# Six dense products of a two-block network as seven block products in place of eight

**Profile.** One profiled execution on the slowest core, in us unless ns is written; L12 is line 12 of the kernel. 1 busy time (PEld: TensorE's weight loads), 2 busy tenths in 40 slices (PEclk: granted clock), 3 DMA queues, 4 the chain that ended last, 5 costly groups with the idle time before them and its releaser, 6 DMA issues. The chain is left out here.

```text
span 3527.3 us, 41424 instructions
## 1 busy us (share of the span) xinstructions
PE 3091.0 (88%) x16699; PEld 1699.1 (48%) x16699; DVE 1129.7 (32%) x2232; ACT 803.1 (23%) x1696; POOL 385.4 (11%) x378
## 2 busy tenths in 40 slices
PE   8998998877766898869767749999999999999999
PEld 4446973322222446433222226555655546656785
DVE  2435643200001105440000042365632213366531
ACT  1411251100001104210000033335421103345310
POOL 0015510200001000111000011200001101210020
PEclk9999999988988999989889879999999999999999
DMA  6431514899997632259999942121021023121221
GB/s 211 167 134 63 210 59 163 343 427 408 413 413 304 228 137 62 73 214 422 402 417 418 419 160 57 47 47 49 1 72 48 26 87 84 48 47 49 72 72 60
DMA packets 172882, 628.98 MB, mean 178 GB/s; under 512 B 70126, under 2 KB 72588, under 8 KB 146704
## 3 DMA queue, kind: packets, MB, share of 16 engines
q1 hardware_dynamic: 146064, 471.46, 35.3%
q10 hardware_dynamic: 8064, 114.30, 7.8%
q0 software_dynamic: 18560, 40.50, 3.3%
HBM read 588.61 MB, written 64.95 MB: 185 GB/s over the span
## 5 line engine op out<-in xcount | busy, mean ns | idle before, releaser
L1582 PE MATMUL banks<-weight_ring,experts_xT 128*32 128x512 f32 (+1 forms) x2240 | 359.8, 603 | 27.1 <-DMA weight_ring<-in_moe_w 16.2
L1600 PE MATMUL banks<-weight_ring,experts_hT 128*32 128x512 f32 (+1 forms) x1216 | 257.9, 655 | 129.5 <-DMA weight_ring<-in_moe_w 127.6
L1582 PEld LDWEIGHTS banks<-weight_ring,experts_xT 128*32 128x32 f32 (+1 forms) x2240 | 106.8, 118 | 226.3 <-issue 218.2
L1600 PE MATMUL banks<-cols,experts_hT 128*32 128x512 f32 (+1 forms) x448 | 175.0, 662 | 41.4 <-DMA cols<-in_moe_w 41.4
L1600 PEld LDWEIGHTS banks<-weight_ring,experts_hT 128*32 128x32 f32 (+1 forms) x1216 | 72.6, 127 | 253.8 <-DMA weight_ring<-in_moe_w 141.8
L2867 ACT ACTIVATE rows<-banks,pairs_low 128x768 f32<-128x768 f32 (+1 forms) x160 | 130.3, 814 | 186.4 <-DVE pairs_low L2922 90.2
L679 PE MATMUL banks<-cols,weight_ring 128*128 128x512 f32 x384 | 171.0, 601 | 1.0 <-PEq L299 1.0
L2840 PE MATMUL banks<-token_cols,weight_ring 128*128 128x512 f32 (+1 forms) x384 | 169.9, 552 | 0.1
L1582 PE MATMUL banks<-cols,experts_xT 128*32 128x512 f32 (+1 forms) x640 | 169.3, 593 | 0.0
L1582 PE MATMUL banks<-experts_slot,experts_xT 128*32 128x512 f32 (+1 forms) x448 | 155.1, 593 | 2.1 <-issue 2.1
L1644 DVE COPY experts_y<-banks 128x512 f32<-128x512 f32 x32 | 22.1, 692 | 385.0 <-PE banks L1600 385.0
(11 more groups left out here) (480 smaller groups left out, 5109.8 us busy)
## 6 DMA issues: line engine op xcount, KB each, us to landing
weight_ring<-in_moe_w SPq DMA_DIRECT2D x96, 2048.0 KB, 22.6
weight_ring<-in_moe_w ACTq DMA_DIRECT2D x36, 2048.0 KB, 16.4
cols<-in_moe_w SPq DMA_DIRECT2D x22, 2048.0 KB, 23.4
experts_slot<-in_moe_w SPq DMA_DIRECT2D x20, 2048.0 KB, 23.8
cols<-in_moe_w ACTq DMA_DIRECT2D x18, 2048.0 KB, 15.8
weight_ring<-in_w_in SPq DMA_DIRECT2D x16, 2048.0 KB, 7.8
weight_ring<-in_w_ada SPq DMA_DIRECT2D x12, 2048.0 KB, 11.2
weight_ring<-in_a_w_in SPq DMA_DIRECT2D x8, 2048.0 KB, 11.5
```

The costliest lines, as they stand in the source:

```text
L1582: mm = pe.matmul(bank[a:a + n, :], self.xT[:, 4 * part + k, a:a + n], slots(r, part)[:, k, c:c + 512], start=part == k == 0, stop=part == ...
L1600: mm = pe.matmul(self.out[c][a:a + n, :], self.hT[:, f, a:a + n], slots(r, 2)[:, f, c * 512:c * 512 + 512], start=f == 0, stop=f == 3)
```

**Timings so far.**

| | before |
|---|---|
| time, median of 3 runs | 3527.77 us |
| time of the profiled execution | 3529.11 us |
| span of the profile | 3527.3 us |
| mean granted clock of TensorE | 0.945 |
| TensorE busy | 3091.0 us (88%) |
| VectorE busy | 1129.7 us (32%) |
| ScalarE busy | 803.1 us (23%) |
| GpSimd busy | 385.4 us (11%) |
| HBM read, written | 588.61 MB, 64.95 MB |

**Task.**

```python
def shared_kv(x, kv_w):
    kv = x @ kv_w                                   # keys and values: 512 x 1024 by 1024 x 2048
    ...
def differential_attention(x, keys, vals, w_q, lam_p, subln_w, w_out, lam_init):
    q = (x @ w_q)...                                # 512 x 1024 by 1024 x 1024
    ...
    return o.reshape(b, t, DA_WIDTH).astype(x.dtype) @ w_out
...
def _merge(a_att, b_att, a_z, b_z, g_a, g_b, w_o_a, w_o_b, w_out):
    ...
    return merged @ w_out                           # 512 tokens, in layer 0 also 256 of context
```

**Patch.** The six products are formed as `Quads`: the tokens, the inner dimension and the weights' columns are halved, VectorE forms four sums of token quarters (S1 to S4) and four of weight quarters (T1 to T4), TensorE forms products P1 to P7 of quarters, and ScalarE and VectorE combine them into the four corners of the result. Keys and queries use column quads (256 tokens wide), values and outputs row quads (512 columns of weights wide). The three key, value and query stages become one, `stage_diff_products`. Its four token sums are written over `K.H`; so the rows are stored to DRAM in the stage before, and loaded again in `stage_differential`. Both outputs use the new `stage_out`.

```diff
@@ stage_differential
             def _(sp):
+                K.load_rows(sp)
                 K.w.issue(sp, K.w.used + K.w.ring)
...
 def differential(K):
-    stage_to_cols(K, "diff_cols", K.H, K.HT, NT)
+    stage_to_cols(K, "diff_cols", K.H, K.HT, NT, first=K.keep_rows)
...
-                stage_gemm(K, "diff_k", with_cond("cols", 0), K.HT, NT, *copy_take(lambda u: KT[:, 4 * u[0] + u[2], :]))
-                stage_gemm(K, "diff_v", with_cond("rows", 2), K.HT, NT,
-                           *copy_take(lambda u: V[:, u[2], 512 * u[0]:512 * u[0] + 512]))
-
-                stage_gemm(K, "diff_q", with_cond("cols", 4), K.HT, NT,
-                           *copy_take(lambda u: K.OT[:, 4 * u[0] + u[2], :], 0.125))
+                tokens = TokenSums(K.HT[:, :, :], [flat_h[:, D * i:D * (i + 1)].rearrange("p (k n) -> p k n", k=4) for i in range(4)])
...
+                stage_diff_products(K, tokens, KT, V, K.OT, temps, row_temps)
...
-        stage_gemm(K, "diff_out", [("rows", KD, 512)] * 2, K.OT, NT, None, residual_take(K, K.H, stats),
-                   beside=expand_rpb(K, wide))
...
+        stage_out(K, "diff_out", tokens, 2, temps, tmp, lambda q, t, h: K.H[:, 2 * q + t, 512 * h:512 * h + 512], stats=stats,
+                  beside=expand_rpb(K, wide))
...
+class RowQuad:
+    def weights(self, slot, i, j):
+        return slot(self.groups[j], 2 * self.kt, 512)[:, i * self.kt:(i + 1) * self.kt, :]
+
+    def pair(self, n, k, w):
+        return self.tokens.block(n, k, self.j), w[:, k, :]
...
+def stage_out(K, name, tokens, nq, temps, tmp, rows, gate=None, stats=None, first=None, stores=(), beside=None):
...
+        @block.tensor
+        def _(pe):
+            F.pe_p1_p2(pe, 0)
+            F.pe_p1_p2(pe, 1)
+            for q in qq:
+                F.pe_p5(pe, q)
+                if q:
+                    F.pe_p4(pe, q - 1)
+                if q >= 2:
+                    F.pe_p1_p2(pe, q)
+                F.pe_p6(pe, q)
+                F.pe_p3(pe, q)
+                F.pe_p7(pe, q)
+            F.pe_p4(pe, nq - 1)
...
+        if gate:
+            @block.gpsimd
+            def _(pool):
+                pool.wait_ge(*K.rows_kept())
+                for q, i in order:
+                    pool.wait_ge(*V.at(f"m{q}_{i}"))
+                    d = rows(q, *corner[i])
+                    pool.tensor_tensor(d, d, place(q, i % 3), ALU.add).then_inc(*G(f"h{q}_{i}"))
...
+            tokens.make(dve, V, 1)
+            F.dve_t1(dve, 0)
+            tokens.make(dve, V, 2)
+            F.dve_t2(dve, 0)
+            tokens.make(dve, V, 4)
+            tokens.make(dve, V, 3)
+            F.dve_t3(dve, 0)
+            F.dve_t4(dve, 0)
...
+def stage_diff_products(K, tokens, KT, V_rows, Q, temps, row_temps):
...
+    quads = cols(KT, {0: 0, 2: 4})
+    quads += [RowQuad(4, 6, j, tokens, row_temps, lambda i, h, j=j: V_rows[:, 2 * j + i, 512 * h:512 * h + 512], 4) for j in range(2)]
+    quads += cols(Q, {8: 0, 10: 4}, 0.125)
...
+            for q in qq:
+                if q == 0:
+                    F.pe_p1_p2(pe, q)
+                    F.pe_p5(pe, q)
+                else:
+                    F.pe_p5(pe, q)
+                    F.pe_p4(pe, q - 1)
+                    F.pe_p1_p2(pe, q)
+                F.pe_p6(pe, q)
+                F.pe_p3(pe, q)
+                F.pe_p7(pe, q)
+                for j in cond_after.get(q, []):
+                    condition(j)
+            F.pe_p4(pe, N - 1)
...
+            dve.wait_ge(*K.rows_kept())
+            tokens.make(dve, V, 1)
+            F.dve_t1(dve, 0)
...
@@ second_layer
-    stage_products(K, f"mixer_out{l}", 2, units, stores=stores, first=load_gates)
+        stage_out(K, f"mixer_out{l}", tokens, nb, temps, tmp, rows,
+                  gate=lambda q, h: GB[:, (2 * q) // NT, 512 * h:512 * h + 512], first=load_gates, stores=stores)
```

More of the change, by code:

```diff
@@ L2488, in differential @@
         stage_to_cols(K, "diff_out_cols", O, K.OT, NT, scale=w[:, 0, :], shift=w[:, 1, :])
[L2489 to L2491 removed]
+    with nc.sbuf_tensor("rpb_wide", [HEADS * RPB_R, DEPTH, 127], F32) as wide, nc.sbuf_tensor("out_stats", [P, NT, 2, 6], F32) as stats, \
+            nc.sbuf_tensor("diff_out_temp", [P, 3 * 2048 + 6 * 512], F32) as more:
+        flat_ht = K.HT[:, :, :].rearrange("p a n -> p (a n)")
+        tokens = TokenSums(K.OT[:, :, :], [flat_ht[:, D * i:D * (i + 1)].rearrange("p (k n) -> p k n", k=4) for i in range(4)])
+        temps = [more[:, 2048 * i:2048 * (i + 1)].rearrange("p (k n) -> p k n", k=4) for i in range(3)]
+        tmp = [more[:, 6144 + 512 * i:6144 + 512 * (i + 1)] for i in range(6)]
+        stage_out(K, "diff_out", tokens, 2, temps, tmp, lambda q, t, h: K.H[:, 2 * q + t, 512 * h:512 * h + 512], stats=stats,
+                  beside=expand_rpb(K, wide))
 RING2 = 3
@@ L3086, in __init__, with quarter, make @@
         self.kt = X.shape[1] // 2
-    def make(self, dve, V):
+    def quarter(self, i, k):
         kt = self.kt
-        def quarter(i, k):
-            return self.X[:, k * kt:(k + 1) * kt, :].rearrange("p k (j h n) -> p h k j n", h=2, n=P)[:, i]
+        return self.X[:, k * kt:(k + 1) * kt, :].rearrange("p k (j h n) -> p h k j n", h=2, n=P)[:, i]
+    def make(self, dve, V, which, tag=""):
         s1, s2, s3, s4 = (s.rearrange("p k (j n) -> p k j n", n=P) for s in self.sums)
[L3096 to L3120, removed]
-class Quads:
[L3128 to L3133, removed]
+        if which == 1:
+            dve.tensor_tensor(s1, self.quarter(1, 0), self.quarter(1, 1), ALU.add).then_inc(*V(f"S1{tag}"))
+        elif which == 2:
+            dve.wait_ge(*V.at(f"S1{tag}"))
+            dve.tensor_tensor(s2, s1, self.quarter(0, 0), ALU.subtract).then_inc(*V(f"S2{tag}"))
+        elif which == 3:
+            dve.tensor_tensor(s3, self.quarter(0, 0), self.quarter(1, 0), ALU.subtract).then_inc(*V(f"S3{tag}"))
+        else:
+            dve.wait_ge(*V.at(f"S2{tag}"))
+            dve.tensor_tensor(s4, self.quarter(0, 1), s2, ALU.subtract).then_inc(*V(f"S4{tag}"))
@@ new lines, in summed, with halves, block @@
+    def summed(self, product):
+        return self.sums[{5: 0, 6: 1, 7: 2, 3: 3}[product]]
+    def halves(self, product, k, nb):
+        if product in (1, 2, 4):
+            return blocks(self.X[:, k if product == 1 else self.kt + k, :], product // 4, nb)
+        return blocked(self.summed(product)[:, k, :], nb)
+    def block(self, product, k, j):
+        if product in (1, 2, 4):
+            j = 2 * j + product // 4
+            return self.X[:, k if product == 1 else self.kt + k, j * P:(j + 1) * P]
+        return self.summed(product)[:, k, j * P:(j + 1) * P]
@@ new lines, with __init__, view @@
+class ColumnQuad:
+    def __init__(self, g, c, nb, tokens, temps, dst, width=512, scale=1.0, tag=""):
+        self.groups = (g,)
+        self.c, self.nb, self.tokens, self.temps, self.dst = c, nb, tokens, temps, dst
+        self.kt, self.width, self.scale, self.tag, self.maker = tokens.kt, width, scale, tag, None
+    def weights(self, slot, i, j):
+        c = self.c + j
+        return slot(self.groups[0], 2 * self.kt, self.width)[:, i * self.kt:(i + 1) * self.kt, c * P:(c + 1) * P]
+    def pair(self, n, k, w):
+        return w[:, k, :], self.tokens.halves(n, k, self.nb)
+    def view(self, bank):
+        return blocked(bank, self.nb)
@@ new lines, with __init__, weights, pair @@
+class RowQuad:
+    def __init__(self, ga, gb, j, tokens, temps, dst, maker, tag=""):
+        self.groups = (ga, gb)
+        self.j, self.tokens, self.temps, self.dst, self.maker = j, tokens, temps, dst, maker
+        self.kt, self.scale, self.tag = tokens.kt, 1.0, tag
+    def weights(self, slot, i, j):
+        return slot(self.groups[j], 2 * self.kt, 512)[:, i * self.kt:(i + 1) * self.kt, :]
+    def pair(self, n, k, w):
+        return self.tokens.block(n, k, self.j), w[:, k, :]
+    def view(self, bank):
+        return bank
@@ L3134, in steps, with __init__ @@
+class Quads:
+    def __init__(self, K, n0, quads, E, S, V, emptied=None):
+        self.K, self.n0, self.quads = K, n0, quads
         self.E, self.S, self.V = E, S, V
+        self.emptied = emptied or (lambda q: S.at(f"e21_{q}"))
+        self.seen = set()
     def bank(self, q, i):
[L3138 to L3145, removed]
@@ L3147, in weights, with maker, makes @@
-    def weights(self, q, i, j):
[L3149 to L3154, removed]
+        return self.quads[q].view(self.K.ps[3 * (q % 2) + i])
+    def maker(self, q):
+        m = self.quads[q].maker
+        return q if m is None else m
+    def makes(self, q):
+        return q < len(self.quads) and self.maker(q) == q
@@ L3156, in product, with slot, landed @@
+    def slot(self, g, k, width):
+        return self.K.w.slot(self.n0 + g, k, width)
+    def weights(self, q, i, j):
+        return self.quads[q].weights(self.slot, i, j)
+    def landed(self, eng, g):
+        if (eng, g) not in self.seen:
+            self.seen.add((eng, g))
```

(227 more changed lines are left out.)

98 lines of the change are left out of this document (43 added, 55 removed).

**Predicted.** The prediction took TensorE as the bound where the change acts. Its terms, 44.8 us from fewer products + 2 - 3 - 1 - 2, summed to about 41 us saved, giving 3487 us, range 3476 to 3503.

**After the run.** Run time went down by 1.1%.

The changed kernel took 3493.2 us, the median of 4 runs (3489.39 to 3494.26), beside 3524.8 us of the kernel before (4 runs, 3520.94 to 3531.97). The medians differ by 31.6 us, 0.9%; the ratio of the runs compared is 0.9891 with a 95% interval of 0.987 to 0.9913. The kernel is faster. The interval of the ratio stands for 31 to 46 us and its middle for 38, so the gain is known to some us only. The forecast was 3487 us (3476 to 3503).

What follows compares the result with a forecast made beforehand.

Steps and rivals of the forecast that it cites:

- the tail: End of the kernel: the tail now passes GpSimd, charged at 1 us.
- Sums hide behind TensorE's products: New VectorE sums, 1.28 or some 2.5 us, hide behind quarter products of 1.7 or 3.4 us, except at the first start.
- The strongest counter-case: Keys, values, queries: waits between quarter products lower the clock for half of roughly 145 us, adding some 73; slower 0.03.
- The first start: Start of the differential products: VectorE waits for a 2 MB store issued behind weight loads before overwriting rows; charged 3 us.
- Two hand-overs fewer: Keys, values and queries: one stage in place of three drops two hand-overs, giving back some 2 us.
- One expert slot comes free later: Expert layer's stream: one prefetched slot comes free only at the output product's end, at most 5 us, charged at 2.
- The three output products: Seven products for eight give back 6.9 us in the differential output, 10.3 and 6.9 in the second block's layers 0 and 1.
- Nothing else moves: Stages outside the changed products: no gain or loss of their own; differential attention was put at 0 us.

**Why the prediction was right, and where its sum was off.**

The direction and the mechanism were right. **The main cause of the gain is that TensorE forms seven quarter products where it formed eight.** The forecast worked that out as 44.8 us from unbroken runs of matmuls at 0.431 us per 512-column record and 0.217 per 256-column record. With one product of each seven formed twice, all else as in the changed kernel, the stages in question grew by 44.2 us in the trace, and the time rose from 3493.2 to 3537.1 us, by 43.9 us (some 50 by the ratios to the kernel before). TensorE's busy time fell by 45.3 us with the change; that this comes so close is partly luck, for with the product put back it was 7.0 us above the kernel before, for the same count of products. The time with the product put back is 0.17 to 0.51% above the kernel before, so merging three stages into one and the other evictions brought no net gain. Between the medians the 44.8 us came to 31.6 (38 by the ratio of the runs), because of costs that the forecast put at 4 us net (3 for the start, 1 for the tail, 2 for a late slot, 2 given back by the hand-overs). The step that was off is this list of costs, with terms that had the wrong wait, the wrong place or the wrong size:

- *Sums hide behind TensorE's products.* Right for the key, value and query stage; in the outputs one addition does not hide (below). Between the products of that stage no wait stands in the trace, and the granted clock there is 1.00. The strongest counter-case, waits that pull the clock down for half of that stage, did not come about; the clock was low (0.53) only in the first 6.56 us.
- *The first start costs 3 us, because VectorE must wait for the store of the rows, issued behind weight loads.* Mis-sized, and the wrong wait. The store is issued ahead of the weight loads of its own stage, behind those of the stage before. What held the start was SyncE: the stage that turns the rows could not end before its last weight load was taken, which the store in front pushed back. Idle time before the first product rose from 2.76 to 8.57 us. With the store alone added to the kernel before, it rose to 7.84 us, without a single new product. The start was slow besides: the first 16 records took 6.75 us behind the 8.57 us of idling, and 3.69 us with three weight loads moved to the next stage, where TensorE idled 1.05 us. In that kernel VectorE's wait for the store did show, and held the first product that needs a sum for 3.21 us, close to the 3 that were charged; but from the transposes to that product it took 7.2 us less than in the changed kernel. *Two hand-overs fewer give back 2 us* does not show either: from the first product to the first score the change saves 20.7 us, what the products alone promise, as the first records are slower than before. The stage was to give back 19.7 us and gave 14.9.
- *One expert slot comes free later, worth 2 us in the expert layer's stream.* Seen, but put in the wrong place. The two 2 MB loads now go out together at the end of the output product, and the layer norm's small parameters, issued behind them, land later: VectorE's wait for them rose from 8.13 to 13.00 us and TensorE's idle time from 14.75 to 19.62. With these loads issued behind the parameters the wait fell to 6.12 us and the kernel took 3485.5 us, 7.7 less by the medians and 2.5 by the ratios. So 4.9 us were lost in the layer norm. Whether the expert layer's stream pays besides is not settled: from the end of the output product to the start of its last products it took 528.7 us with the parameters first, 535.5 in the changed kernel, and 531.5 and 538.3 in two more traces with the loads first.
- *The three output products give back 24.1 us, less 1 us for the tail.* Mis-sized: 5.8 + 7.6 + 5.8 = 19.2 us. In each the last product waits about 0.8 us for VectorE's addition of the corner before it. In layer 0 the first 32 records took 15.67 us, in layer 1 13.97; the granted clock was 0.54 in the first 3.63 us in layer 0. That is no sure price of the change: with the store alone added to the kernel before, the plain product in layer 0 started at 0.52 as well and took 84.3 us, not 82.6. Why the clock was low was not tested. The tail, charged at 1 us, cost 0.1 in layer 1 (4.55 us behind the last matmul, before 4.49).
- *Nothing else moves.* The attention behind the products took 92.4 us, before 95.7, at a granted clock of 0.97 against 0.93. Its instructions are the same, and the 3.3 us lie within its scatter: in four traces with the new products it took 91.9 to 98.3 us at 0.97 to 0.92, and with the store alone added to the kernel before 93.3 us at 0.97.

The terms missed are -4.8, -2.9, -3.9 and +3.3 us, together -8.3 of a sum of 40.8, which leaves 32.5 us by the stages of the two traces. Without the attention's 3.3 us, which the change did not earn, it is 29.2; the median times differ by 31.6.

**What to carry to other kernels.**

Where a trace shows the matmul engine in unbroken runs, and half-width matmuls at half price, the saving of a scheme with fewer products can be read off before it is built; here 44.8 us were foreseen, and the stages grew by 44.2 when the eighth product was put back. What it loses is lost at the seams, not inside: look at which transfers the change puts in front of others in an issue queue, and at who waits for the engine that issues them. Small loads that a next stage needs at once belong ahead of prefetches: here the order of two loads against two others took 6.9 us of waiting away, a fifth of the gain between the medians, though how much of it reached the kernel's time was not settled. Where the same code scatters by some us between traces, as the attention and the expert layer do here, a difference of that size in one pair of traces is no effect of a change.

**What the runs showed of the hardware.**

With transfers under way, SyncE's issue instructions were not all short. In the stage that turns the rows the kernel before issued three 2 MB loads, which took 0.37, 0.57 and 5.01 us to issue. In the changed kernel, with a 2 MB store in front of them, the four issues took 0.37, 0.50, 4.75 and 6.09 us, with all DMA engines busy (shares of 1.03 to 1.05). In these traces an issue is not free behind outstanding transfers, and a stage that ends when all its engines have ended waits for it.

The layer norm's parameters took from issue to use 12.4 us behind two 2 MB loads in the changed kernel (1489.80 to 1502.15), 7.5 behind one in the kernel before (1508.00 to 1515.48), and 5.5 when issued ahead of both (1485.07 to 1490.52), so the second 2 MB load ahead cost the small one 4.9 us. The Trainium skill says on its page "DMA: Bandwidth & Descriptors", section "Queues, rings and completion order", that each DMA engine consumes descriptors in ring order; the steps from 7.5 to 12.4 us agree.

Behind a gap TensorE's granted clock went either way. In the changed kernel the first 16 records of the products ran at 0.53, near the lower level of 1.2 GHz, after 8.57 us of idling, and took 6.75 us. With three weight loads moved to the next stage the same 16 records ran at 1.00 (2.4 GHz) after 1.05 us of idling, and took 3.69 us; TensorE then idled 3.21 us and went on at 1.00. In the kernel before, the start behind 2.76 us ran at 0.53 for its first 3.41 us. The output product of layer 0 started behind 2.01 us at 1.00 in the kernel before, at 0.54 in the changed kernel. So the length of the gap alone does not decide it, and what does is not shown here. Where the clock was low, the gap cost more than its own length: 3.1 us more in the changed kernel's first records.
